# Differential attention: main and context units in alternation, one head after the other

**Profiler page.** The page is one execution under the profiler, slowest core; times in us unless marked ns, Lnnn a source line. Parts: engine busy times, 40 slices in busy tenths (PEclk is TensorE's granted clock), DMA queues, the critical chain, the costliest instruction groups (busy, mean ns, idle before and its releaser), DMA issues.

```text
span 4107.1 us, 62719 instructions
## 1 busy us (share of the span) xinstructions
PE 3774.8 (92%) x23710; PEld 3159.0 (77%) x23710; DVE 2351.7 (57%) x3653; ACT 1738.7 (42%) x2529; POOL 67.1 (2%) x32
## 2 busy tenths in 40 slices
PE   8999989999999999998778799979899999999998
PEld 8977679999987769997655699945677877676655
DVE  7565545656555545654362655522455555588887
ACT  5522334435531334433242233413244444477776
POOL 0000020000000011000000000000000000000000
PEclk9999999999999999999899899999899999999998
DMA  6421545555441445554201355512155555599996
GB/s 200 149 88 58 164 135 177 156 182 164 144 139 42 144 134 159 177 179 128 82 21 41 123 183 164 182 43 67 41 174 176 182 171 187 188 337 338 337 336 253
DMA packets 180287, 651.72 MB, mean 159 GB/s; under 512 B 20032, under 2 KB 22080, under 8 KB 179472
## 3 DMA queue, kind: packets, MB, share of 16 engines
q1 hardware_dynamic: 178992, 642.62, 48.1%
q0 software_dynamic: 1120, 6.67, 0.5%
HBM read 648.16 MB, written 1.05 MB: 158 GB/s over the span
## 4 chain that ended last, share of the span: by engine, by line
PE 83%; DVE 11%; ACT 3%; issue 2%; DMA 0%; ACTq 0%; DVEq 0%; SPq 0%; POOL 0%
PE bank L712 13%; PE bank L713 13%; PE bank L714 13%; PE bank L1068 5%; PE bank L1070 5%; PE bank L1069 5%; PE bank L346 4%; PE bank L1585 3%; PE bank L1092 3%; PE bank L1094 3%; PE bank L1093 3%; PE bank L537 1%; DVE moe_w_low L1191 1%; PE bank L397 1%; PE bank L558 1%
## 5 line engine op out<-in xcount | busy, mean ns | idle before, releaser
L1191 DVE TENSOR_TENSOR moe_w_low<-ring,moe_w_high 128x1024 fp32r<-128x1024 f32 x528 | 639.7, 1224 | 262.9 <-ACT moe_w_high L1131 254.4
L1131 ACT ACTIVATE moe_w_high<-ring 128x1024 fp32r<-128x1024 f32 x528 | 555.8, 1060 | 329.3 <-PE bank L1070 216.2
L749 DVE TENSOR_TENSOR gates_w_low<-ring,gates_w_high 128x1024 fp32r<-128x1024 f32 x244 | 319.2, 1314 | 237.5 <-ACT gates_w_high L734 237.3
L1068 PE MATMUL bank<-moe_w_high,picked_high 128*128 128x512 f32 (+4 forms) x968 | 390.1, 403 | 27.0 <-DVE moe_w_low L1191 27.0
L1070 PE MATMUL bank<-moe_w_high,picked_low 128*128 128x512 f32 (+4 forms) x968 | 383.1, 396 | 0.0
L1069 PE MATMUL bank<-moe_w_low,picked_high 128*128 128x512 f32 (+4 forms) x968 | 382.6, 395 | 0.0
L734 ACT ACTIVATE gates_w_high<-ring 128x1024 fp32r<-128x1024 f32 x244 | 256.5, 1055 | 250.6 <-PE bank L714 250.6
L712 PE MATMUL bank<-first_x_high,first_w_high 128*128 128x256 f32 x848 | 244.7, 289 | 1.3 <-DVE first_w_low L749 1.0
L713 PE MATMUL bank<-first_x_high,first_w_low 128*128 128x256 f32 x848 | 242.5, 286 | 0.0
L714 PE MATMUL bank<-first_x_low,first_w_high 128*128 128x256 f32 x848 | 242.2, 286 | 0.0
L1068 PEld LDWEIGHTS bank<-moe_w_high,picked_high 128*128 128x128 f32 (+4 forms) x968 | 164.8, 170 | 90.4 <-DVE moe_w_low L1191 32.8
(11 more groups left out here) (472 smaller groups left out, 9494.0 us busy)
## 6 DMA issues: line engine op xcount, KB each, us to landing
ring<-in_moe SPq DMA_DIRECT2D x528, 512.0 KB, 4.9
ring<-in_w_in SPq DMA_DIRECT2D x186, 512.0 KB, 3.6
ring<-in_w_ffn SPq DMA_DIRECT2D x132, 512.0 KB, 3.7
ring<-in_even_ffn SPq DMA_DIRECT2D x132, 512.0 KB, 3.7
ring<-in_mod_w SPq DMA_DIRECT2D x96, 512.0 KB, 3.6
ring<-in_w_branch SPq DMA_DIRECT2D x48, 512.0 KB, 3.6
ring<-in_w_mem SPq DMA_DIRECT2D x32, 512.0 KB, 4.2
ring<-in_even_in SPq DMA_DIRECT2D x20, 512.0 KB, 3.6
```

The costliest lines, as they stand in the source:

```text
L749: subtract(low[:, s % 3, :], ring[:, g % RING, :], high[:, s % 3, :], ALU.subtract)\
L1068: mm(out, xh, wh, start=i == 0, stop=False)
L1131: nc.scalar.activation(high[:, (s0 + q) % 3, :], ring[:, (g0 + q) % RING, :], ACT.Copy).then_inc(c.sem("high_ready"), 1)
L1191: tt(low[:, (s0 + q) % 3, :], ring[:, (g0 + q) % RING, :], high[:, (s0 + q) % 3, :], ALU.subtract)\
```

**Timings so far.**

- median of three runs: 4117.63 us
- profiled execution: 4108.94 us
- its span: 4107.1 us
- TensorE busy in the span: 92%
- VectorE / ScalarE busy in the span: 57% / 42%
- first matmul of the 24 units to the last copy of them: 2109.5 to 2176.7 us

**Reference program.**

```python
DIFF_HEAD_DIM = 64; DIFF_V_DIM = 128; DIFF_HEADS = 6
def diff_attn_block(q1, q2, k1, k2, v, lam):
    scale = DIFF_HEAD_DIM ** -0.5
    s1 = jnp.einsum('bqhd,bkhd->bhqk', q1, k1).astype(F32) * scale
    s2 = jnp.einsum('bqhd,bkhd->bhqk', q2, k2).astype(F32) * scale
    a = jax.nn.softmax(s1, axis=-1) - lam * jax.nn.softmax(s2, axis=-1)
    return jnp.einsum('bhqk,bkhe->bqhe', a.astype(v.dtype), v)

# in even_mixer
k_all = jnp.concatenate([k_lat, k_ctx], axis=1)
attn_lat = sweep_query_blocks(lambda b1, b2: diff_attn_block(b1, b2, k1, k2, v_all, lam), ...)
attn_ctx = diff_attn_block(q_ctx[..., 0, :], q_ctx[..., 1, :], k_ctx[..., 0, :], k_ctx[..., 1, :], v_ctx, lam)
```

**Change tried.** The loop over the streams moves from the outside to the inside, so the list alternates: main unit, context unit of the same block and head, next head, and so on. The 24 units, their instructions and their operands are the same.

```diff
         def diff_units():
             units = []
-            for s in range(2):
-                k0, nk = (0, T2) if s == 0 else (T, T)
-                for p in range(NP2):
-                    for h in range(DH):
+            for p in range(NP2):
+                for h in range(DH):
+                    for s in range(2):
+                        k0, nk = (0, T2) if s == 0 else (T, T)
                         q = slice(s * T + p * P, s * T + (p + 1) * P)
                         units.append(dict(...))
```

**Estimate beforehand.** VectorE was taken to bound both halves; stalls 6.2, start +0.5, passage -0.2 and end +0.5 sum to 7.0 us, added to a median of 4117.63 for 4124.6 us (+0.17%), range 4108 to 4138.

**After the run.** About level: a run takes 0.27% more time than it did.

Over 12 runs the changed kernel takes 4128.52 us in the median (4117.09 to 4132.63), the kernel before 4117.74 (4106.95 to 4122.87, 12 runs). The ratio is 1.0027, 95% interval 1.0019 to 1.0035: 11 us slower, between 8 and 14. The profiled execution took 4123.33 us, its span is 4121.5.

The account below looks back on a forecast made before the run.

Parts of the forecast that it names:

- What bounds the stage: Both halves of the stage: VectorE is the first engine, floor 61.7 us in any order, about 0.4 us to win.
- Turn A: Loop turn after a context back, fronts context then main: VectorE waits for main logits, ten times 0.62 us, 6.2 us.
- Turn B: Loop turn after a main back, fronts main then context: context logits ready in time, no stall, nothing regained.
- The start: Start of the stage: back(0) waits longer for ScalarE because a context front is 0.54 us shorter, +0.5 us.
- The end: Last `out` groups of the stage: unit 22 is a main one with four more records, +0.5 us.
- the passage: Between main and context halves: VectorE's idle wait of 0.17 us for logits goes away, -0.2 us.
- a rival that would take the whole stage: TensorE granted 1.2 instead of 2.4 GHz all along the stage: 34 us, 4152 us; chance 4%.
- the second rival: Sums behind the stage meet another clock: up to -5 or +2 us, 4121 us put on it; chance 12%.
- the upper bound of the sum: Whole change: 6.9 for stalls, +0.5 start, -0.2 passage, +0.9 end at half clock, 8.1 us.
- the sign that the clock stays at 1.00 but for the ends of the stage: TensorE's granted clock in the changed kernel's stage: expected to stay at 1.00 except at its start and end.
- the limit of what can be told from none: Measured kernel time: about 0.5%, 20.6 us, can be told from no change; a loss inside that was forecast.

Follow-up runs that it names:

- copy_first: Changed (alternating) kernel with ScalarE's copy of unit u-2 moved ahead of the exponentials of unit u; 4121.23 us, ratio 1.0014 against the kernel before.
- logits_first: Changed (alternating) kernel with TensorE's logits of unit u+1 moved ahead of out(u-3), ScalarE's order unchanged; ratio 1.0008 against the kernel before.

**Why the prediction was right, and where it was short.**

**What bounds the stage** was read rightly: VectorE, in both halves. That this order can win nothing followed, and the version with both losses removed agrees with it (0.9996).

**Turn A** was right to 0.01 us at full clock, by the four start times above. Ten stalls were predicted and ten came, each ahead of a main unit, 0.62 us from start to start: a pair of units lasts 5.76 us (2135.92 to 2141.68) instead of 5.14. Both edits that take away the cause, one on ScalarE and one on TensorE, take the nine full-clock waits away, and the same edit on TensorE in the old order shortens VectorE's part of the stage by 0.23 us only. This is shown.

**Turn B** has no stall in any profile at full clock, as said. **The start** is +0.53 (0.72 instead of 0.19), as said. **The end** was put at +0.5 and is +0.2 (2.96 against 2.80 us in the profiles, and 2.18 against 2.02 at the full clock in the two kernels with the logits ahead): the one term that was too large. The part before it, 8.38 us, is 9 x 0.62 + 2.48 (the first stall, 2.40 and the 0.08 by which the page counts less) + 0.53 - 0.24 (the passage, 0.17 by the page) to within 0.03.

**The term that was too small is TensorE's clock.** I gave the clock inside the stage a chance of 4% as a rival that would take the whole stage, and wrote that it would stay at 1.00 but for the start and end. It fell, for 10.2 us behind the first fronts, in each of three profiles: one stall of 2.48 instead of 0.62, +1.9, which stood in the sum at nothing. Holding the clock gave back these 1.9, less 0.6 that the fill itself cost at the end. I compared the alternation with the context half, which had held its clock with gaps as frequent. What I left out was the place where the clock had only just risen, and that there TensorE's work shrinks from 1.52 to 1.10 us in 3.3. The profiles with other starts show that this is no matter of the first turns alone, and why the clock falls where it does stays open; that the half level costs this, and that work in TensorE's gaps takes it away, is shown. The sums behind the stage, +1.06, are the second rival: it was priced at -5 to +2 and came as a small loss (0.5 in L496, 0.6 in L510). By the Trainium skill, "TensorE: Matmul & The Clock Gate", section "A second HAM failure mode: psum-queue depth-cycling", small gaps between groups of matmuls can make the clock swing between its levels. The context half did not show it; the alternation does, with waits of 1.4 to 2.4 us beside the 0.53.

Sum: 7.0 predicted, 9.6 in the profile, 11 (8 to 14) in the times; 7.0 + 1.9 for the clock + 1.1 for the sums behind - 0.3 for the end = 9.7. The 9.6 lie above the 8.1 that I gave as the upper bound of the sum, and the sign that the clock stays at 1.00 but for the ends of the stage did not come. What is left between 9.6 and 11 is inside the interval, and no experiment here could tell it from nothing. The 4128.52 us lie in the range, but that was 30 us wide, so this alone says little; the start times of turn A say more. The change is inside the 0.5% that was called the limit of what can be told from none, though 12 runs now resolve it: my bound for that was too wide.

**What to carry to other kernels.**

Where three engines walk through one list at fixed distances, the order of unlike units decides what stands in front of what: find for each wait what is queued behind it, and carry one turn through for every combination of kinds that the new order makes, since the sum of work on the bounding engine can't show it. The late copy did no harm by itself; the logits queued behind the `out` that waited for it did. Moving them ahead removed the stalls as well as making the copy earlier. An engine that isn't the bound can still become late by its clock: here it did when the order left it less to do. And compare the ends of a stage at the same clock, or 0.8 us of clock passes for an effect of the edit.

**What the runs showed of the hardware that was not expected.**

- The half level came back 3.4 us after the clock had risen, and lasted 10.2 us, at the same place in three profiles whose absolute times differ by up to 9 us, and in copy_first and logits_first. With 14 matmuls ahead of the stage it came in four other places, three of them 3.4 us long.
- In those three stretches TensorE is busy 3.40 of 3.40 us, in a stage where it has 1.4 us of idle time a pair at full clock (1.14 and 0.30): there the half level shows in the waits of VectorE, not as idle time of TensorE. In the stretch of 10.2 us it is busy 8.52.
- The two logits matmuls of a unit use 64 rows of weights each and write two banks, and the reader of the first bank gets no start over the second: in the earlier trace rows the maximum over the first bank begins 0.03 us behind the end of the whole group of four records, and so in the turn A shown above (2140.52 + 1.13 = 2141.65, and 2141.68), although each bank has its own semaphore. Whether one of them alone would be read earlier was not tried.
